# Expert capacities, run order and the place of the overflow loop in a two-layer hybrid encoder with top-2 mixture of experts

## What was changed

Orders 0 and 1 get two blocks instead of three. The two blocks saved go to orders 18 and 19 (`HEAVY` 18 to 20), so the list still has 60 blocks; the ranks in `RUN` shift with it. The overflow loop stands behind place 6 (block 11) instead of place 12 (block 23). It is now two loops: an outer one of 7 steps with one branch each, and four passes within a step that is taken, where it was 26 steps with a branch each. If there is one overflow block, four passes run. Two small vector operations on the capacities are added.

```diff
-MAX_EXTRA = 26
+MAX_EXTRA = 28
+GROUP = 4
...
-HEAVY = 18
+HEAVY = 20
 TRIPLE = 7
-CAP = [3, 3, 5, 4, 3, 3, 3] + [2] * (HEAVY - TRIPLE) + [1] * (NE - HEAVY)
+FIXED = 2
+CAP = [2, 2, 5, 4, 3, 3, 3] + [2] * (HEAVY - TRIPLE) + [1] * (NE - HEAVY)
...
-RUN = ([0, 1, 18, 7, 19, 6, 20, 8, 21, 5, 22, 9, 23, 3, 24, 10, 25, 2, 26, 27, 4]
+RUN = ([0, 1, 20, 7, 21, 6, 22, 8, 23, 5, 24, 9, 25, 3, 26, 10, 27, 2, 4]
        + list(range(11, HEAVY)) + [28, 29, 30, 31])
...
-MORE_PLACE = 12
-MORE_UNIT = 5
+MORE_PLACE = 6
+MORE_UNIT = 2
...
-                with sp.Fori(0, MAX_EXTRA) as u:
-                    with sp.If(n_more > u):
-                        e = sp.value_load(more_i[0:1, bass.ds(u, 1)], min_val=0, max_val=NE - 1)
-                        sp.wait_ge(o["dn_done"], u + 1)
...
+                with sp.Fori(0, MAX_EXTRA // GROUP) as group:
+                    with sp.If(n_more > group * GROUP):
+                        with sp.Fori(group * GROUP, group * GROUP + GROUP) as u:
+                            e = sp.value_load(more_i[0:1, bass.ds(u, 1)], min_val=0, max_val=NE - 1)
+                            sp.wait_ge(o["dn_done"], u + 1)
...
```

The loops of GpSimd, TensorE, ScalarE and VectorE are changed in the same way. VectorE's capacities:

```diff
                 then(v.tensor_tensor(ncap, ncap, ovb, ALU.add))
+                then(v.tensor_scalar(ovb, order, float(FIXED), None, ALU.is_lt))
+                then(v.tensor_tensor(ncap, ncap, ovb, ALU.subtract))
```

More of the change, by code:

```diff
@@ L314, in trunk @@
         hit = arena[0:1, 9984:9984 + MAX_EXTRA * NE].rearrange("p (n e) -> p n e", n=MAX_EXTRA)
[L315 to L318, removed]
+        slot_f = view(arena, 10880, 2, NCOL)
+        slot_i = arena[:, 11104:11104 + NCOL].bitcast(I32)
+        pick8 = view(arena, 11216, 5, 2 * TT)
+        ord_f = view(arena, 5248, NE + 1)
         stage = view(ring_gu0, 3072, 3, D)
@@ L529, in _ @@
                 sp.wait_ge(S["dn_done"], gone(MORE_PLACE, l))
-                with sp.Fori(0, MAX_EXTRA) as u:
-                    with sp.If(n_more > u):
-                        e = sp.value_load(more_i[0:1, bass.ds(u, 1)], min_val=0, max_val=NE - 1)
-                        sp.wait_ge(o["dn_done"], u + 1)
-                        sp.dma_start(GU[0].rearrange("p k n -> p (k n)"), gu_rows(l, e)).then_inc(o["w_in"], 16)
-                        sp.dma_start(DN[0].rearrange("p k n -> p (k n)"), dn_rows(l, e)).then_inc(o["w_in"], 16)
+                with sp.Fori(0, MAX_EXTRA // GROUP) as group:
[3 more added lines that the diff above has]
+                            sp.wait_ge(o["dn_done"], u + 1)
+                            sp.dma_start(GU[0].rearrange("p k n -> p (k n)"), gu_rows(l, e)).then_inc(o["w_in"], 16)
+                            sp.dma_start(DN[0].rearrange("p k n -> p (k n)"), dn_rows(l, e)).then_inc(o["w_in"], 16)
                 sp.wait_ge(S["more_pe"], l + 1)
@@ L670, in _ @@
                 n_more = pool.value_load(more_i[0:1, 31:32], min_val=0, max_val=MAX_EXTRA)
[L671 to L687, removed]
@@ new lines, in _ @@
+                with pool.Fori(0, MAX_EXTRA // GROUP) as group:
+                    with pool.If(n_more > group * GROUP):
+                        with pool.Fori(group * GROUP, group * GROUP + GROUP) as u:
+                            g.tensor_copy(idx_in[0:ROWS, :], tok_idx[0:ROWS, bass.ds(u + OVCOL, 1)]).then_inc(o["idx"], 1)
+                            g.tensor_copy(idx_out[:, :], out_idx[:, bass.ds(u + OVCOL, 1)]).then_inc(o["idx"], 1)
+                            pool.wait_ge(o["idx"], u * 2 + 2)
+                            pool.sem_inc(S["pool_step"], 1)
+                            g.indirect_dma_start(xg[0:ROWS, MORE_SET, :], None, xn_dram,
+                                                 bass.IndirectOffsetOnAxis(ap=idx_in[0:ROWS, :], axis=0),
+                                                 bounds_check=SEQ - 1, oob_is_err=False).then_inc(o["gathered"], 16)
+                            pool.wait_ge(o["yo"], u + 1)
+                            pool.sem_inc(S["pool_step"], 1)
+                            g.indirect_dma_start(ys_dram, bass.IndirectOffsetOnAxis(ap=idx_out[:, :], axis=0),
+                                                 yo[:, 0, :], None, bounds_check=2 * TILES * SEQ - 1,
+                                                 oob_is_err=False).then_inc(o["scattered"], 16)
+                            pool.wait_ge(o["gathered"], u * 16 + 16)
+                            pool.wait_ge(o["scattered"], u * 16 + 16)
+                            pool.sem_inc(S["pool_step"], 1)
@@ L1082, in more_blocks @@
                     n_more = pe.value_load(more_i[0:1, 31:32], min_val=0, max_val=MAX_EXTRA)
[L1083 to L1094, removed]
+                    with pe.Fori(0, MAX_EXTRA // GROUP) as group:
+                        with pe.If(n_more > group * GROUP):
+                            with pe.Fori(group * GROUP, group * GROUP + GROUP) as u:
+                                pe.wait_ge(o["gathered"], u * 16 + 16)
+                                for k in range(KT):
+                                    last = tr(ps[:, k // 4, (k % 4) * P:(k % 4 + 1) * P], xg[:, MORE_SET, chunk(1, k)], ident[:, :])
+                                last.then_inc(o["xT_made"], 1)
+                                pe.wait_ge(o["xT_ready"], u + 1)
+                                pe.wait_ge(o["w_in"], u * 32 + 32)
+                                gate_up(2, xgT[:, MORE_SET, :, 0:ROWS], GU[0], range(KT)).then_inc(o["gu_done"], 1)
+                                pe.wait_ge(o["hmidT"], u + 1)
+                                down(5, hmidT[:, 0, :], DN[0]).then_inc(o["dn_done"], 1)
+                                pe.wait_ge(o["yo"], u + 1)
                     pe.sem_inc(S["more_pe"], 1)
@@ L1365, in more_blocks @@
                     n_more = act.value_load(more_i[0:1, 31:32], min_val=0, max_val=MAX_EXTRA)
[L1366 to L1374, removed]
+                    with act.Fori(0, MAX_EXTRA // GROUP) as group:
+                        with act.If(n_more > group * GROUP):
+                            with act.Fori(group * GROUP, group * GROUP + GROUP) as ub:
+                                act.wait_ge(o["xT_made"], ub + 1)
+                                for k in range(KT):
+                                    last = A(xgT[:, MORE_SET, k, :], ps[:, k // 4, (k % 4) * P:(k % 4 + 1) * P], ACT.Identity,
+                                             scale=scale_col[:, u, k:k + 1], bias=shift_col[:, u, k:k + 1])
+                                last.then_inc(o["xT_ready"], 1)
+                                act.wait_ge(o["gu_done"], ub + 1)
+                                A(hsil[:, 0, :], ps[:, 2, 0:QF], ACT.Silu).then_inc(o["sil"], 1)
                 for n in range(NB):
@@ L1939, in more_blocks @@
                     n_more = dve.value_load(more_i[0:1, 31:32], min_val=0, max_val=MAX_EXTRA)
[L1940 to L1952, removed]
+                    with dve.Fori(0, MAX_EXTRA // GROUP) as group:
+                        with dve.If(n_more > group * GROUP):
+                            with dve.Fori(group * GROUP, group * GROUP + GROUP) as ub:
+                                dve.wait_ge(o["sil"], ub + 1)
+                                v.tensor_tensor(hmid[:, 0, :], hsil[:, 0, :], ps[:, 2, QF:2 * QF], ALU.mult
+                                                ).then_inc(o["hmid"], 1)
+                                dve.wait_ge(o["hmid"], ub + 1)
+                                v.transpose(hmidT[:, 0, :], hmid[:, 0, :].rearrange("p (f k) -> p k f", k=FT)
+                                            ).then_inc(o["hmidT"], 1)
+                                dve.wait_ge(o["dn_done"], ub + 2)
+                                v.scalar_tensor_tensor(out=yo[:, 0, :], in0=ps[:, 5, 0:QD],
+                                                       scalar=wtab[:, bass.ds(ub + OVCOL, 1)],
+                                                       in1=gate_bc[:, 1, l * QD:(l + 1) * QD], op0=ALU.mult, op1=ALU.mult
+                                                       ).then_inc(o["yo"], 1)
                     dve.wait_ge(S["more_pool"], l + 1)
```

## What the kernel has to compute

```python
D_MODEL, SEQ, DEPTH, N_EXPERTS, TOP_K = 1024, 512, 2, 32, 2   # D_EXPERT = 512
for i in range(DEPTH):
    ...                                   # mixer i, residual
    h = modulate(x, norm_ffn[i], sh2, sc2)
    ht = h.reshape(B * S, D)
    idx, wts = route(ht, w_router, router_bias)      # which two experts each token goes to
    y = moe(ht, idx, wts, moe_w_gu[i], moe_w_dn[i])
    x = x + g2[:, None, :] * y.reshape(B, S, D)

def expert_block(args):                   # in moe: for every block of rows of one expert
    xb, e = args
    g, u = jnp.split(xb @ w_gu[e], 2, axis=-1)
    return (jax.nn.silu(g) * u) @ w_dn[e]
```

## Baseline

| | before |
|---|---|
| median of 3 runs | 1812.54 us (1811.62 to 1814.29) |
| profiled execution: time, span | 1822.43 us, 1820.6 us |
| busy share of the span | PE 78%, PEld 49%, DVE 39%, ACT 17%, POOL 17% |
| chain that ended last | PE 49%, DMA 32%, DVE 11%, issue 5% |
| most of DMA in that chain | ring_gu<-in_moe_w_gu_dram 22%, arena<-in_moe_w_gu_dram 6% |
| expert loads issued | 64 of 4096 KB, 64 of 2048 KB |
| gate-and-up matmuls of the experts (PE) | 454.3 to 1793.8 us, none in the mixer of the second layer |
| start to start of two blocks of one expert, no wait between | 5.18 us (504.30 to 509.48 us) |

### Profiler output for the unedited kernel

How to read it: one execution, slowest core, us unless ns; L and a number is a source line. 1 busy time by engine, 2 the same in 40 slices (tenths; PEclk the granted TensorE clock), 3 DMA queues, 4 the chain that set the end, 5 groups by cost and what they waited for, 6 DMA issues and landing times.

```text
span 1820.6 us, 34317 instructions
## 1 busy us (share of the span) xinstructions
PE 1426.9 (78%) x14271; PEld 883.5 (49%) x14271; DVE 706.5 (39%) x1250; ACT 307.4 (17%) x656; POOL 309.8 (17%) x356
## 2 busy tenths in 40 slices
PE   3999999997985748887754999795787748887853
PEld 3644777566653425554422444345463426545531
DVE  5674777756221202221103399875312111212112
ACT  3344444111100001000002233211100000100000
POOL 1001111002221222322100111100332111222200
PEclk9998999986997979998977999895898878988976
DMA  9633222474899999999994221025699998999996
GB/s 369 243 153 147 85 81 70 161 281 184 351 392 407 401 410 387 386 405 409 422 404 191 69 86 54 0 116 208 249 385 390 398 425 328 404 406 400 420 429 254
DMA packets 65276, 517.12 MB, mean 284 GB/s; under 512 B 12860, under 2 KB 25557, under 8 KB 47475
## 3 DMA queue, kind: packets, MB, share of 16 engines
q1 hardware_dynamic: 51600, 497.96, 68.9%
q0 software_dynamic: 11616, 16.85, 2.8%
q10 hardware_dynamic: 1922, 0.29, 0.1%
HBM read 507.70 MB, written 22.02 MB: 291 GB/s over the span
## 4 chain that ended last, share of the span: by engine, by line
PE 49%; DMA 32%; DVE 11%; issue 5%; ACT 1%; SPq 1%; POOL 1%; POOLq 0%; DVEq 0%; ACTq 0%
DMA ring_gu<-in_moe_w_gu_dram 22%; PE ps L1055 14%; PE ps L1062 6%; DMA arena<-in_moe_w_gu_dram 6%; PE ps L857 3%; PE ps L972 3%; PE ps L748 3%; PE ps L884 3%; PE ps L937 2%; DVE ring_dn L1741 2%; PE ps L791 2%; DMA arena<-xn_dram,tok_idx 2%; PE ps L870 2%; PE ps L771 2%; PE ps L819 2%
## 5 line engine op out<-in xcount | busy, mean ns | idle before, releaser
L1055 PE MATMUL ps<-ring_gu,arena 128*32 128x256 f32 x4992 | 333.3, 412 | 149.0 <-DMA ring_gu<-in_moe_w_gu_dram 94.3
L1055 PEld LDWEIGHTS ps<-ring_gu,arena 128*32 128x32 f32 x4992 | 204.4, 118 | 254.8 <-issue 106.8
L1963 DVE TENSOR_TENSOR arena<-arena,ps 128x128 f32<-128x128 f32 x120 | 34.6, 288 | 742.9 <-ACT arena L1384 736.8
L1055 PE MATMUL ps<-arena 128*32 128x256 f32 x2688 | 189.4, 436 | 83.2 <-DMA arena<-in_moe_w_gu_dram 83.2
L653 POOL DMA_INDIRECT ys_dram<-arena,out_idx x120 | 119.3, 994 | 740.1 <-DVE arena L1925 699.8
L1384 ACT ACTIVATE arena<-ps 128x128 f32<-128x128 f32 x120 | 33.4, 278 | 926.8 <-PE ps L1055 776.1
L1062 PE MATMUL ps<-ring_dn,arena 128*32 128x256 f32 x2496 | 172.3, 380 | 14.9 <-issue 13.8
L1055 PEld LDWEIGHTS ps<-arena 128*32 128x32 f32 x2688 | 105.3, 125 | 156.7 <-DMA arena<-in_moe_w_gu_dram 64.8
L1062 PEld LDWEIGHTS ps<-ring_dn,arena 128*32 128x32 f32 x2496 | 99.8, 110 | 69.2 <-issue 30.8
L646 POOL DMA_INDIRECT arena<-xn_dram,tok_idx x120 | 111.5, 930 | 121.3 <-issue 63.3
L937 PE MATMUL ps<-arena 128*128 128x512 f32 x256 | 110.6, 592 | 1.0 <-ACT arena L1176 1.0
(11 more groups left out here) (309 smaller groups left out, 1631.6 us busy)
## 6 DMA issues: line engine op xcount, KB each, us to landing
ring_gu<-in_moe_w_gu_dram SPq DMA_DIRECT2D x44, 4096.0 KB
ring_dn<-in_moe_w_dn_dram SPq DMA_DIRECT2D x44, 2048.0 KB
arena<-in_moe_w_gu_dram SPq DMA_DIRECT2D x20, 4096.0 KB
arena<-in_moe_w_dn_dram SPq DMA_DIRECT2D x20, 2048.0 KB
ring_gu<-in_w_ada_dram SPq DMA_DIRECT2D x12, 2048.0 KB, 20.4
ring_gu<-in_w_ada_dram SPq DMA_DIRECT2D x48, 512.0 KB, 3.5
arena<-in_rnn_w_in_dram SPq DMA_DIRECT2D x8, 1024.0 KB, 7.7
ring_dn<-ys_dram SPq DMA_DIRECT2D x8, 1024.0 KB, 7.9
```

Source lines behind the costliest of these rows:

```text
L1055: last = mm(ps[s_ * ROWS:(s_ + 1) * ROWS, pb, 0:2 * QF].rearrange("p (a b) -> p a b", a=2), rows[:, k, :], pair[:, :, s_, :], start=(k == ...
```

## Timing with the edit

The kernel needs nearly the same time, 0.32% less.

The changed kernel takes 1805.7 us (median of 12 runs, 1803.06 to 1812.17) against 1812.39 us (12 runs, 1811.17 to 1816.81); ratio 0.9968, 95% interval 0.9957 to 0.9978. It is faster, by about 6 us, where 16 us were forecast.

A forecast was written before the change was run, and what follows sets the result against it. Weight traffic was taken as the bound, so only idle DMA time counted: 5.0 + 4.2 + 1.4 + 7.2 = 17.8 us, less 1.5 us, leaving 16 us. Forecast 1796 us, range 1789 to 1804.

The forecast's parts named there:

- Weight traffic bounds the stage: Both mixtures of experts: DMA share near 1.0, TensorE waits for weights, so only idle DMA time can be won.
- The two start pauses: Ahead of the fourth expert's load in each layer: 5.0 and 4.2 us of idle DMA, nearly all closing with two blocks.
- The pauses behind the overflow loop: Behind each layer's loop: 1.4 and 7.2 us of idle DMA, closing with seven branches behind a one-block expert.
- Overflow passes: Expert 0 or 1 over 64 rows: four passes run, 20 to 25 us each, about 1,900 us; chance of slower 0.04.

## Review

### Why the prediction was right on the direction and wrong on the size

**Main cause of the measured outcome.** The kernel is about 6 us faster (ratio 0.9968, 0.9957 to 0.9978) because experts 0 and 1 leave their weight slots one block earlier. With two blocks the fourth expert's load is issued 14.45 and 13.84 us after the third's, and the DMA engines do not stand still there. With three blocks, in an otherwise like kernel (loop of seven steps, same early place, the order of some one-block experts changed with the capacities), it was 21.41 and 21.11 us, the DMA engines stood still for 2.0 and 4.0 us in the 20 us window there, and the ratio to the old kernel was 1.0002 (0.9983 to 1.0021). The expert stages of the two layers (from the issue of the third load to the reading back of the experts' results), 509.58 and 510.33 us long in that kernel, are 507.85 and 505.77 us with two blocks: 6.3 us together. That is as much as the gain of the medians, but it compares one execution of each: a trace of the two-block kernel with 28 branches in its loop, whose ratio is 0.9968 too, has stages only 2.7 us shorter in sum. So the cause rests on the two ratios and on the pauses that are gone, and the size in the traces is loose.

**Weight traffic bounds the stage: right.** Between the two ends of an expert stage the DMA share is 0.97 to 1.03 in every window of 20 us in the changed kernel, and holding TensorE there costs nothing that the times show as long as loads are under way: with 28 branches in the loop instead of seven it stood still for 23.03 us and not 7.30 us, and the kernel kept its 0.9968. The Trainium skill, "DMA: Bandwidth & Descriptors", section "Issuing engines are not separate DMA queues", says that transfers of all issuing engines share the same 16 DMA engines and interleave. The traces agree: in the first expert stage of the changed kernel the loads issued by SyncE took 93.9% of the time of the 16 engines, and GpSimd's gathers and scatters 4.8% of the time of the same 16.

**The two start pauses: right in kind, too large.** The prediction read 5.0 and 4.2 us of idle DMA from shares of 0.75 and 0.79 ahead of the fourth expert's load, and held that nearly all of it closes when that load goes out one block, 5.2 us, earlier. It closed, and the load goes out 7.0 and 7.3 us earlier than with three blocks. But the other five executions with three blocks show 0.87 to 0.90 in the first layer's window, 2.0 to 2.6 us. The trace that was read had small stalls of TensorE in the down projection at the time when that load goes out elsewhere:

```profile
468.12 1.93 PE L1055 MATMUL ps<-ring_gu,arena 128*32 128x256 f32 x32
472.51 0.65 PE L1062 MATMUL ps<-ring_dn,arena 128*32 128x256 f32 x5 [0.79 <-issue]
473.94 0.45 PE L1062 MATMUL ps<-ring_dn,arena 128*32 128x256 f32 x4 [0.78 <-issue]
...
474.15 0.34 SPq L516 DMA_DIRECT2D ring_gu<-in_moe_w_gu_dram  x1
```

In that trace the load went out 24.29 us behind the third and 4.10 us after the recorded end (470.05 us) of the gate-and-up matmuls that it waits for. Two more traces of the same kernel have 20.39 and 20.41 us and no such stalls in that stretch, and in the third trace the load follows the end of those matmuls (469.96 us) by 0.21 us. The stalls and the late load came together; what caused both is not shown. 9.2 us was the forecast for both starts; about 6 us is what came.

**The pauses behind the overflow loop: the step that failed.** The prediction said that the loop, which held TensorE for 21.93 us in the first layer, let the ring of weight slots run full, and counted the idle DMA of 1.4 and 7.2 us behind the two loops, nearly half of its sum, as a property of the old kernel with its 26 branches. A second and a third trace of the unchanged kernel have the same loop (23.29 and 23.49 us in the second layer, 26.70 us in the first trace) and 0.4 and 0.6 us of idle DMA in the two windows behind it in place of 7.2 us; in the first layer it is 0.4 and 1.6 us in place of 1.4 us. Grouping the loop alone, in its old place, cut it from 21.93 to 7.48 us in the first layer and gave a ratio of 1.0016 (0.9996 to 1.0037): no gain, by the interval 0.7 us at most. So the term of 8.6 us was worth nothing that the times show. The inference "the loop causes the pause" rested on one execution in which TensorE also had other stalls; that those stalls used up the slack fits, as only that trace has both and as its weight loads on TensorE took 883.5 us in all against 820.4 and 827.4 us in the other two, but no run put such stalls in alone, so it stays open why that execution paused there. The loop of seven steps was also put at about 6 us and took 7.3 us, which had no effect.

**The trace was not a usual execution.** It took 1822.43 us, 10 us above the kernel's median, which stood in the table before the prediction. The text beside that table put this down to the profiler; the changed kernel's profiled execution, 0.1 us below its median, speaks against it. A sum read from that trace came close to the difference of the two traced executions (16.9 us), and not to that of the medians (6.7 us), and even that closeness is luck. 3.8 us of the 16.9 us lie ahead of the first layer's third expert load, where both kernels do the same work; there the granted clock of TensorE was 0.79 between 140 and 180 us in all three traces of the old kernel and 0.91 in that of the changed one, and the same pair of matmuls took 2.08 us in the first trace of the old kernel (granted clock 0.51 from 155 to 157 us, the lower level of 1.2 GHz) and 1.13 us in the changed one (1.00, the higher level of 2.4 GHz); old kernel first:

```profile
155.29 2.08 PE L724 MATMUL ps<-gate_bc,ones 128*128 128x512 f32 x2
...
155.08 1.13 PE L728 MATMUL ps<-gate_bc,ones 128*128 128x512 f32 x2
```

The first layer's expert stage became only 2.3 us shorter, where pauses of 5.0 and 1.4 us were to close; the second's became 10.3 us shorter. By the DMA records the idle time of the first stage did fall by 9.1 us, but a 32 KB weight packet took 1280 ns in the mean and not 1267 ns. Timed again, the unchanged kernel had a ratio of 1.0003 (0.9982 to 1.0023) and ran between 1807.43 and 1820.81 us.

**Overflow passes: right.** The changed kernel has the same 14271 matmuls as before, so no group of four passes ran. The bytes of the first gathers had made that likely for expert 0; for expert 1 in the second layer they had left it open.

**What stays open.** None of the three traced executions of the old kernel is near its median (1822.43, 1823.49, 1820.10 us), so its usual pauses are taken from kernels that differ from it in the loop alone or in the loop and the order. Longer weight packets are seen between the first traces of the old and the changed kernel (1267 and 1275 against 1280 and 1280 ns), but not where the two-block and the three-block kernel with the early loop are compared (1280 and 1280 against 1281 and 1285 ns for 32 KB); in a second trace of the old kernel they took 1274 and 1280 ns, so short packets too belong to the first trace. No run has two blocks with the loop left behind place 12, so it is not shown whether the early place is needed for the gain; alone, without the two blocks, it brought none.

### What to carry to other kernels

Before a pause in a trace is priced, compare the traced execution's time with the median: here it was 10 us above, some of what the trace showed was peculiar to it, and a forecast of 16 us became 6 us. A second trace of the same kernel showed which pauses stay. In a stage bound by weight traffic through a ring, look at when slots come free: one block less on the first experts was worth 6 us, while 14 to 16 us less of idle TensorE in each layer's overflow loop was worth nothing. A branch that holds back the issue of loads should stand right behind the work that frees the slot: two blocks later the ratio was 1.0094 in place of 1.0002, in kernels that otherwise differ only in the order of some experts, and the DMA engines stood still for 12.4 us in the two windows around the loops.

### What the runs showed of the hardware

- A loop over passes that are not taken costs about 0.8 us a pass on TensorE: 21.93 us for 26 branches and 23.03 us for 28 in the first layer, and 7.30 us for seven, about 1.0 us each. It varies: in the second layer of kernels with the loop behind place 12 it was 23.29 to 26.70 us for 26 and 10.27 us for seven. The Trainium skill, "Runtime: NRT & Kernel Launch", section "Instruction fetch mechanics", says that a taken branch to a page outside the window must fetch it first and so stalls. The traces show the gaps, put down to "issue"; they don't show what the time is spent on.
- Where TensorE was faster just ahead of it, a stage started later; that the one caused the other is argued from the order of events and not shown. Ahead of the second layer's stage, 16 matmuls of line 1015 took 3.77 or 3.78 us in all three traces of the unchanged kernel, at the lower level of the clock (granted 0.50 to 0.52 there, 1.2 GHz). The 16 matmuls of line 1020 behind them took 3.75 us in the first trace, but 2.04 us in the second and the third, where the mean granted clock of the ten us around them was 0.84 and 0.82 instead of 0.67, and 1.00, the higher level of 2.4 GHz, from 1276 to 1278 us in the third. The third weight load, which waits for what follows these matmuls, then went out 5.8 us after their start instead of 7.6 us, while the first gather kept its distance of 1.99 us. In the third trace the load was issued at 1281.75 us and the fourth gather from 1281.66 us on; in the first trace the fourth gather (1284.01 us) was out before the load (1285.40 us). TensorE waited 13.14 and 13.25 us for its rows instead of 5.23 us, and the fourth load followed the third after 28.6 us instead of 22.7 us. In all four three-block traces with the slow matmuls (3.73 to 3.76 us) the wait was 5.2 to 5.4 us. That the weight load delayed the gathers is a guess from this; no run separated it by holding the load back.
